# Mixing stage: norm factors spread inside a projection, gate logarithms in pairs, squares of the last heads ahead of a conversion

**Profile.** How to read it: one execution, slowest core, us unless ns; L and a number is a source line. 1 busy time by engine, 2 the same in 40 slices (tenths; PEclk the granted TensorE clock), 3 DMA queues, 4 the chain that set the end, 5 groups by cost and what they waited for, 6 DMA issues and landing times.

```text
span 2318.8 us, 29339 instructions
## 1 busy us (share of the span) xinstructions
PE 2230.3 (96%) x10442; PEld 1831.1 (79%) x10442; DVE 955.6 (41%) x1453; ACT 843.5 (36%) x1245; POOL 900.0 (39%) x379
## 2 busy tenths in 40 slices
PE   8999999999999999999989889999999989999999
PEld 6888886788786788888867668888887768888887
DVE  5222222453524522222235755555322885555500
ACT  5332323423423332333324534444322553444421
POOL 3444443322462344444432124444443104444453
PEclk9999999999999999999999879999999879999999
DMA  5333333212342233233331022323333102323332
GB/s 177 94 94 101 104 100 98 73 55 64 100 144 66 73 96 100 94 94 106 109 112 54 29 63 85 97 90 102 107 109 118 37 19 91 91 91 104 95 110 81
DMA packets 58686, 210.26 MB, mean 91 GB/s; under 512 B 6640, under 2 KB 7408, under 8 KB 58224
## 3 DMA queue, kind: packets, MB, share of 16 engines
q1 hardware_dynamic: 56736, 202.07, 28.9%
q10 hardware_dynamic: 1872, 7.10, 0.8%
HBM read 207.05 MB, written 2.10 MB: 90 GB/s over the span
## 4 chain that ended last, share of the span: by engine, by line
PE 74%; issue 13%; DVE 6%; POOL 6%; ACT 1%; DMA 0%; POOLq 0%; DVEq 0%; ACTq 0%
PE psum L216 22%; PE psum L217 22%; PE psum L218 22%; POOL w_lo L181 6%; PE psum L234 1%; PE psum L235 1%; PE psum L236 1%; DVE swa_s L2166 1%; PE psum L1247 1%; PE psum L1222 1%; DVE swa_most L2172 1%; PE psum L806 1%; DVE swa_s L2184 1%; PE psum L2004 0%; PE psum L802 0%
## 5 line engine op out<-in xcount | busy, mean ns | idle before, releaser
L181 POOL TENSOR_TENSOR w_lo<-w_raw,w_hi 128x1024 fp32r<-128x1024 f32 x375 | 899.8, 2406 | 1399.9 <-ACT w_hi L170 1399.7
L216 PE MATMUL psum<-x_hi,w_hi 128*128 128x512 f32 x1808 | 717.6, 397 | 20.8 <-DVE w_lo L188 9.6
L217 PE MATMUL psum<-x_lo,w_hi 128*128 128x512 f32 x1808 | 712.0, 394 | 0.0
L218 PE MATMUL psum<-x_hi,w_lo 128*128 128x512 f32 x1808 | 711.2, 393 | 0.0
L170 ACT ACTIVATE w_hi<-w_raw 128x1024 fp32r<-128x1024 f32 x379 | 394.1, 1053 | 610.5 <-PE psum L218 572.5
L216 PEld LDWEIGHTS psum<-x_hi,w_hi 128*128 128x128 f32 x1808 | 344.3, 190 | 96.7 <-DVE w_lo L188 9.6
L218 PEld LDWEIGHTS psum<-x_hi,w_lo 128*128 128x128 f32 x1808 | 343.7, 190 | 73.6
L217 PEld LDWEIGHTS psum<-x_lo,w_hi 128*128 128x128 f32 x1808 | 344.0, 190 | 72.1 <-issue 0.2
L256 DVE SCALAR_TENSOR_TENSOR x<-psum,x 128x512 f32<-128x512 f32 x64 | 44.3, 692 | 389.7 <-PE psum L218 389.7
L217 PE MATMUL psum<-ffn_hidden_lo,w_hi 128*128 128x512 f32 x352 | 137.0, 389 | 0.0
L218 PE MATMUL psum<-ffn_hidden_hi,w_lo 128*128 128x512 f32 x352 | 137.0, 389 | 0.0
(11 more groups left out here) (311 smaller groups left out, 2614.3 us busy)
## 6 DMA issues: line engine op xcount, KB each, us to landing
w_raw<-in_stream SPq DMA_DIRECT2D x379, 512.0 KB, 3.6
swa_bias<-in_swa_bias ACTq DMA_DIRECT2D x1, 2048.0 KB, 9.5
out<-x SPq DMA_DIRECT2D x8, 256.0 KB, 4.6
ab_bias<-in_ab_bias ACTq DMA_DIRECT2D x1, 1792.0 KB, 7.0
x<-in_x_in SPq DMA_DIRECT2D x4, 256.0 KB, 7.1
x<-in_x_in ACTq DMA_DIRECT2D x4, 256.0 KB, 7.0
xattn_mem<-in_mem ACTq DMA_DIRECT2D x1, 1024.0 KB, 4.8
mix_k_turned<-in_gate_w ACTq DMA_DIRECT2D x1, 256.0 KB, 3.6
```

The source lines that it names most:

```text
L181: pool.tensor_tensor(self.w_lo[:, split, :], self.w_raw[:, raw, :], self.w_hi[:, split, :].bitcast(F32), ALU.subtract).then_inc(self.w_lo_ ...
L216: pe.matmul(out, w_hi, hi[:, k0 + j, :], start=first and j == order[0], stop=False)
L217: pe.matmul(out, w_hi, lo[:, k0 + j, :], start=False, stop=False)
L218: mm = pe.matmul(out, w_lo, hi[:, k0 + j, :], start=False, stop=last and j == order[-1])
```

**Timings so far.**

| | us |
|---|---|
| median of 3 runs | 2314.94 |
| lowest, highest | 2314.53, 2321.07 |
| profiled execution, its own time | 2320.56 |
| span of the profile | 2318.8 |
| TensorE busy in the span | 2230.3 (96%) |
| VectorE busy | 955.6 (41%) |
| ScalarE busy | 843.5 (36%) |
| GpSimd busy | 900.0 (39%) |

**Computes.**

```python
x = x + 0.5 * swiglu(rms_norm(x, ffn1_norm), ...)
x = x + token_mixing(rms_norm(x, mix_norm), w_in, ...)      # the stage that changes
x = x + memory_cross_attention(rms_norm(x, xattn_norm), ...)
...

def rms_norm(x, g):
    xf = x.astype(jnp.float32)
    y = xf * lax.rsqrt(jnp.mean(xf * xf, axis=-1, keepdims=True) + EPS)
    return (y * g.astype(jnp.float32)).astype(x.dtype)

def gla_chunked(q, k, v, g):
    """Forward-direction gated linear attention, chunked form.
    q,k,g: (B,H,S,dk) float32 (g = log forget gate <= 0); v: (B,H,S,dv).
    S_t = diag(a_t) S_{t-1} + k_t^T v_t ;  o_t = q_t S_t."""
    b_, h_, s_, dk = q.shape
    dv = v.shape[-1]
    n = s_ // CHUNK
    q = q.reshape(b_, h_, n, CHUNK, dk)
    k = k.reshape(b_, h_, n, CHUNK, dk)
    v = v.reshape(b_, h_, n, CHUNK, dv)
    bcum = jnp.cumsum(g.reshape(b_, h_, n, CHUNK, dk), axis=3)
    b_last = bcum[:, :, :, -1:, :]
    q_in = q * jnp.exp(bcum)
    k_in = k * jnp.exp(-bcum)
    mask = jnp.tril(jnp.ones((CHUNK, CHUNK), dtype=bool))
    att = jnp.einsum('bhncd,bhnmd->bhncm', q_in, k_in)
    att = jnp.where(mask, att, 0.0)
    o_intra = jnp.einsum('bhncm,bhnmv->bhncv', att, v)
    k_st = k * jnp.exp(b_last - bcum)
    d_state = jnp.einsum('bhncd,bhncv->bhndv', k_st, v)
    decay = jnp.exp(b_last[:, :, :, 0, :])

    def step(state, inp):
        dec, ds = inp
        return dec[..., None] * state + ds, state

    init = jnp.zeros((b_, h_, dk, dv), jnp.float32)
    _, states = lax.scan(step, init, (jnp.moveaxis(decay, 2, 0), jnp.moveaxis(d_state, 2, 0)))
    states = jnp.moveaxis(states, 0, 2)
    o_inter = jnp.einsum('bhncd,bhndv->bhncv', q_in, states)
    return (o_intra + o_inter).reshape(b_, h_, s_, dv)

def low_rank_log_gate(z, w2, b2):
    zf = z.astype(jnp.float32) @ w2.astype(jnp.float32) + b2.astype(jnp.float32)
    lg = jax.nn.log_sigmoid(zf) / GATE_TAU
    bsz, s_ = z.shape[0], z.shape[1]
    return lg.reshape(bsz, s_, GLA_HEADS, GLA_DK).transpose(0, 2, 1, 3)

def token_mixing(h, w_in, gf_w, gf_b, gb_w, gb_b, gla_norm, conv_w, conv_b, w_out):
    bsz, s_, _ = h.shape
    proj = h @ w_in
    idx = np.cumsum(IN_SPLITS)[:-1].tolist()
    q, k, v, r, zf, zb, bg, cg, xv = jnp.split(proj, idx, axis=-1)
    qh = to_heads(q, GLA_HEADS).astype(jnp.float32) * (GLA_DK ** -0.5)
    kh = to_heads(k, GLA_HEADS).astype(jnp.float32)
    vh = to_heads(v, GLA_HEADS).astype(jnp.float32)
    g_fwd = low_rank_log_gate(zf, gf_w, gf_b)
    g_bwd = low_rank_log_gate(zb, gb_w, gb_b)
    o_fwd = gla_chunked(qh, kh, vh, g_fwd)
    flip = lambda t: jnp.flip(t, axis=2)
    o_bwd = flip(gla_chunked(flip(qh), flip(kh), flip(vh), flip(g_bwd)))
    o = o_fwd + o_bwd
    o = o * lax.rsqrt(jnp.mean(o * o, axis=-1, keepdims=True) + EPS)
    o = o * gla_norm.astype(jnp.float32).reshape(GLA_HEADS, 1, GLA_DV)
    o = o.transpose(0, 2, 1, 3).reshape(bsz, s_, GLA_VAL_W).astype(h.dtype)
    a_out = o * jax.nn.silu(r)
    u = cg * xv
    u_prev = jnp.pad(u[:, :-1], ((0, 0), (1, 0), (0, 0)))
    u_next = jnp.pad(u[:, 1:], ((0, 0), (0, 1), (0, 0)))
    conv = conv_w[0] * u_prev + conv_w[1] * u + conv_w[2] * u_next + conv_b
    c_out = bg * conv
    return jnp.concatenate([a_out, c_out], axis=-1) @ w_out
```

**Change tried.** The four transposes of the stage's norm factors run after three tiles of q0 and not after all eight; two memsets go ahead of the norm factors and z is read before the third memset. The gate logarithms work on two gates at a time, in other buffers, ordered by function (Abs, Exp, Ln), and without a wait for the first sums; v0's `ahead` goes before the first exponentials, and the first two gate sums go before k1 is read. At the end, the squares of heads 2 and 3 go ahead of the split at r3, their norm factors are spread after six tiles of r3, r3 is read after head 2 is finished, and head 2's rounding goes ahead of the last SiLU.

```diff
--- before.py
+++ after.py
@@ -217,6 +217,12 @@
             pe.matmul(out, w_hi, lo[:, k0 + j, :], start=False, stop=False)
             mm = pe.matmul(out, w_lo, hi[:, k0 + j, :], start=False, stop=last and j == order[-1])
         return mm.then_inc(self.units_done, 1) if done else mm
+
+    def products_around(self, out, u, hi, lo, at, between):
+
+        self.products(out, u, u, hi, lo, order=range(at), last=False, done=False)
+        between()
+        return self.products(out, u, u, hi, lo, order=range(at, UNIT_TILES), first=False)
 
     def token_products(self, outs, u, hi, lo, k_tiles, width, first, last):
 
@@ -696,6 +702,8 @@
             self.masks = sb("masks", [P, 2, P])
             self.z = self.o[:, 0, :]
 
+            self.gate_logs = (self.q_in, self.k_in)
+
             self.r = [self.k_in[:, 0, :], self.k_in[:, 1, :], self.q_in[:, 0, :], self.q_in[:, 1, :]]
             self.gate_w = self.k_turned[:].rearrange("p b f -> p (b f)")
             self.o_root, self.o_rstd = sb("o_root", [P, 4, 2 * TB]), sb("o_rstd", [P, 4, 2 * TB])
@@ -749,6 +757,9 @@
             c.products(take(name)[0:width, :], u, u, c.x_hi, c.x_lo, width=width,
                        x_needed=norm.split_n if name == "z" else None)
 
+        def project_around(name, at, between):
+            c.products_around(take(name), self.unit(name), c.x_hi, c.x_lo, at, between)
+
         def scores(s):
 
             d = s % 2
@@ -829,8 +840,7 @@
 
         project("z", 32)
         norm.tensor_stat()
-        project("q0")
-        norm.tensor_spread()
+        project_around("q0", 3, norm.tensor_spread)
         project("q1")
         pe.wait_ge(self.turn_read.sem, 1)
         pe.wait_ge(self.consts, 32)
@@ -867,29 +877,30 @@
         project("r2")
         stat(2)
         stat(3)
-        project("r3")
-        spread(2)
-        spread(3)
+
+        def spreads():
+            spread(2)
+            spread(3)
+        project_around("r3", 6, spreads)
         self.out.tensor(pe)
 
 
     def scalar(self, act):
         c, norm = self.c, self.norm
-        rows = (c.row_c, c.row_d)
         chain = self.scalar_steps
 
         def ahead(name):
             c.split_ahead(self.unit(name), self.unit(name))
 
-        def gate_log(g):
-
-            row = rows[g % 2]
-            act.wait_ge(self.gate_biased, g + 1)
-            if g >= 2:
-                act.wait_ge(self.gate_summed, g - 1)
-            chain.own(act, act.activation(row[:], self.cum[:, g, :], ACT.Abs))
-            chain.own(act, act.activation(row[:], row[:], ACT.Exp, scale=-1.0))
-            act.activation(row[:], row[:], ACT.Ln, bias=1.0).then_inc(self.gate_log, 1)
+        def gate_logs():
+
+            for n, log in enumerate(self.gate_logs):
+                act.wait_ge(self.gate_biased, 2 * n + 2)
+                chain.own(act, act.activation(log[:], self.cum[:, 2 * n:2 * n + 2, :], ACT.Abs))
+            for log in self.gate_logs:
+                chain.own(act, act.activation(log[:], log[:], ACT.Exp, scale=-1.0))
+            for log in self.gate_logs:
+                act.activation(log[:], log[:], ACT.Ln, bias=1.0).then_inc(self.gate_log, 1)
 
         def exps(s):
             p, d = s // 2, s % 2
@@ -928,11 +939,11 @@
         norm.scalar_root()
         for name in ("q0", "q1", "k0"):
             ahead(name)
-        for g in range(4):
-            gate_log(g)
-        ahead("k1")
+        gate_logs()
+        for name in ("k1", "v0"):
+            ahead(name)
         exps(0)
-        for name in ("v0", "v1", "v2", "v3"):
+        for name in ("v1", "v2", "v3"):
             ahead(name)
         for s in range(4):
             ahead(f"cg{s}")
@@ -956,14 +967,14 @@
         silu(1)
         upper(4, 0, self.o[:, 0, :], 5)
         upper(5, 1, self.o[:, 1, :], 6)
-        ahead("r3")
         squared(2)
         squared(3)
+        ahead("r3")
         stat_root(2)
         stat_root(3)
         silu(2)
+        upper(6, 2, self.o[:, 0, :], 7)
         silu(3)
-        upper(6, 2, self.o[:, 0, :], 7)
         upper(7, 3, self.o[:, 1, :], 8)
         self.out.scalar(act)
 
@@ -990,8 +1001,8 @@
 
         def gate_sum(g):
 
-            dve.wait_ge(self.gate_log, g + 1)
-            chain.own(dve, dve.scalar_tensor_tensor(x_row, self.cum[:, g, :], 0.0, (c.row_c, c.row_d)[g % 2][:],
+            dve.wait_ge(self.gate_log, g // 2 + 1)
+            chain.own(dve, dve.scalar_tensor_tensor(x_row, self.cum[:, g, :], 0.0, self.gate_logs[g // 2][:, g % 2, :],
                                                     ALU.min, ALU.subtract))
             if g < 2:
                 log_gate, out = x_row, self.cum[:, g, :]
@@ -1067,12 +1078,11 @@
                                               self.r[h], ALU.mult, ALU.mult), self.mixed_ready, 5 + h)
             lower(4 + h, h, self.o[:, h % 2, :])
 
-        norm.vector_rstd()
-
         chain.own(dve, dve.memset(c.root[:], 1.0))
         chain.own(dve, dve.memset(c.root[:].rearrange("p (n c) -> p n c", c=CHUNK)[:, :, 0:1], 0.0))
+        norm.vector_rstd()
+        take("z", self.z[0:32, :], c.rstd[0:32, :], 32)
         chain.own(dve, dve.memset(self.att[:], 0.0))
-        take("z", self.z[0:32, :], c.rstd[0:32, :], 32)
         take("q0", self.q[:, 0, :], c.rstd[:])
         take("q1", self.q[:, 1, :], c.rstd[:])
         for g in range(4):
@@ -1080,9 +1090,11 @@
             own(dve, dve.tensor_scalar(self.cum[:, g, :], c.bank(4 + g), c.column("gate_b", g), None, ALU.add),
                 self.gate_biased, g + 1)
         take("k0", self.k[:, 0, :], c.rstd[:])
+        gate_sum(0)
+        gate_sum(1)
         take("k1", self.k[:, 1, :], c.rstd[:])
-        for g in range(4):
-            gate_sum(g)
+        gate_sum(2)
+        gate_sum(3)
         prepare(0)
         dve.wait_ge(c.units_done, self.unit("v3") + 1)
         for b in range(TB):
@@ -1124,10 +1136,10 @@
         take("r2", self.r[2], c.rstd[:])
         rstd(2)
         rstd(3)
-        take("r3", self.r[3], c.rstd[:])
         normed(2)
         normed(3)
         finish(2)
+        take("r3", self.r[3], c.rstd[:])
         finish(3)
         self.out.vector(dve)
```

**Effect.** The kernel now needs 1.1% less time.

| | before | after |
|---|---|---|
| median, us | 2318.0 (4 runs, 2314.53 to 2321.07) | 2290.4 (4 runs, 2290.25 to 2295.94) |
| span of the profile, us | 2318.8 | 2288.4 |
| TensorE busy, us | 2230.3 | 2207.7 |
| mean granted clock | 0.971 | 0.981 |

The ratio is 0.9889, with a 95% interval of 0.9871 to 0.9907: 1.1% faster, by more than was forecast.

The account below looks back on a forecast made before the run. TensorE, 96% busy, was taken to bound the kernel, so only its idle time and half-speed stretches could be won. 6.3 + 7.8 + 1.7 + 1.3 = 17.1 us gave 2298.0 us, between 2294.5 and 2302.5.

Parts of the forecast that it names:

- 4.6 us before the projection q1: Mixing stage: TensorE's wait until VectorE has read z goes; with 1.7 us of lower clock behind it, 6.3 us.
- 5.2 us before the value unit v2: Mixing stage: TensorE's wait for v2's late split goes; with 2.6 us of lower clock behind it, 7.8 us.
- 1.7 us before the statistics of the last heads: Mixing stage: TensorE's wait goes, since the squares can be done before r2 ends; 1.7 us.
- the sum's account of the lower clock: 1.2 GHz stretches after the three waits lose 1.7, 2.6 and 2.6 us; the last was counted half, 1.3 us.
- two stretches at 1.2 GHz behind small matmuls: Mixing stage: the dip behind the gate matmuls stays, and small matmuls bring one without a wait; no gain counted.
- half of another: Slow stretch after the last heads' squares: it may stay, so half was counted, 1.3 us.
- outside the stage, where the prediction expected nothing: Rest of the kernel: nothing else lies on the path, so no gain was counted there.
- that last wait at about 1 us: End of the mixing stage: the last tile of the output projection still waits about 1 us.
- v2's split near 403 us instead of 425: ScalarE: six gate logarithm operations, about 6.2 us plus two loads, bring v2's split near 403; TensorE needs it near 418.
- The 1.2 GHz stretches behind the waits: Mixing stage: 1.7 us after q1's wait and 2.6 us after v2's go, and half of the last, 1.3 us.
- the one behind the gate matmuls: Mixing stage: the clock dip behind the gate matmuls stays; no gain counted.
- the one behind the first statistics: Mixing stage: the 3.5 us at 0.52, named as a stretch following small matmuls without a wait; no gain counted.

Follow-up runs that it names:

- the head of the stage changed alone: Kernel before, changed only so: norm factors spread after three tiles of q0, two memsets go ahead, z read before the third; 2308.8 us, ratio 0.9961.

**Why the prediction was too small.**

The prediction gave 2298.0 us, with 2294.5 us as its lower end; 2290.4 us was measured. It named three waits of TensorE in the mixing stage: 4.6 us before the projection q1, until VectorE has read z behind the norm factors and a memset; 5.2 us before the value unit v2, split too late behind the gate logarithms; 1.7 us before the statistics of the last heads, whose squares stood behind a conversion. What bounds the kernel, where these came from and what the change does to them were right. The step that failed is the sum's account of the lower clock: it counted nothing for two stretches at 1.2 GHz behind small matmuls (3.4 us), counted half of another and left out the small matmuls inside it (2.1 us). A smaller part of the miss lies outside the stage, where the prediction expected nothing.

- **The waits, forecast 4.6 + 5.2 + 1.7 = 11.5 us, measured 11.7 us.** Each part of the change, done alone, removed its own wait and left the other two. The trace after shows one wait of TensorE in the stage, 0.9 us for the last mixed tile, where there were four with 12.6 us. The forecast had that last wait at about 1 us.
- **The gate logarithms, forecast: v2's split near 403 us instead of 425.** It starts at 402.2. Six operations of 1024 columns with two table loads replace twelve of 512 with eight loads and a wait for the first sums, and TensorE no longer waits for it. With this part alone the 5.2 us wait was gone.
- **The 1.2 GHz stretches behind the waits, forecast 1.7 + 2.6 us, and half of the last 2.6: too small by about 2.1 us.** The first two are gone, as forecast. The one behind the last squares went whole (2.6 us and not 1.3), and the sixteen small matmuls inside it were forecast at no gain at all; they run from 2.70 us in 1.84 us. With the end of the stage changed alone, the stage was 5.3 us shorter, and these terms were all in it; the clock's moments agreed with those before.
- **The stretches behind small matmuls without a wait: forecast to stay, gone.** The prediction said in so many words that the one behind the gate matmuls (four matmuls with 32 rows that compute the gates) stays, and it named the one behind the first statistics as what small matmuls bring without a wait, and counted nothing for it. Before, they cost 1.7 us each; after, neither is there. This is the largest miss, 3.4 of the 5.7 us by which the stage (22.8 us measured, 17.1 forecast) was misjudged.

The main cause of the measured outcome is that TensorE's waits in the mixing stage are gone, 11.7 us. The other part is 11.1 us that five stretches of half clock had cost, together 22.8 us in the two traces: 4.3 us behind the two long waits, 3.4 us at the last squares, 3.4 us behind small matmuls. Of the 11.1, the forecast had 5.6. The two traced runs differ by 30.4 us in all (spans of 2318.8 and 2288.4), more than the 25.7 us that the ratio 0.9889 makes of 2318 us, so the pair of traces is somewhat kinder to the change than the timed runs.

Why the two stretches behind small matmuls went, although the change does not touch these matmuls, is shown, as far as single traces can, for one of them. They need no wait to appear. With eight extra full-size matmuls in the kernel after, 1.8 us and no wait, the stretch behind the first statistics (the sums of squares of heads 0 and 1) was there (granted clock 0.51 over 3.5 us), the one behind the gate matmuls was not. With thirteen, 3.0 us, both were there (0.51 and 0.51), and the stage was 6.1 us longer for 3.0 us of added work. So a run of small matmuls can be followed by half clock without a wait, and the same run is followed by it or not, depending on when it falls.

What the clock does at a given moment of the kernel differs between runs as well. In the first layer, whose code is the same in all, the first matmul at full clock starts at 14.87 us in the trace before and at 13.19 us in the trace after, at 14.89 with eight extra matmuls and at 14.81 with thirteen. This sorts the comparisons:

- **Behind the first statistics: displaced by the new gate logarithms.** Before and with the gate logarithms changed alone (14.87 and 14.72 us), the stretch is there and then gone. With the head of the stage changed alone and in the kernel after (13.12 and 13.19), again there and then gone. In both pairs the matmuls had come some 8 us earlier.
- **Behind the gate matmuls: open.** The traces that have it with the old head (before, the gate logarithms alone, the end alone) rise at 14.7 to 14.9 us, and those that lost it with the new head and nothing added (the head alone, after) at 13.1 and 13.2. So the edit and the run are not separated for these 1.7 us. With eight and thirteen extra matmuls (14.89 and 14.81) it was absent and then present, 1.0 us of displacement apart.
- **Behind the last squares: gone with the end of the stage alone** (14.87 and 14.76 us). Yet with the gate logarithms changed alone the wait of 1.7 us stood as before and had no low stretch behind it, so the wait does not by itself bring one.

That the change won the stretches behind small matmuls is luck: with eight or thirteen more matmuls ahead of them, one or both were back. The timed runs were mostly as good as the traced one: three of four of the kernel after took 2290.25 to 2290.45 us, the fourth 2295.94, and with the eight extra matmuls three of four took 2295.21 to 2295.95, 5.4 us more by the medians for 1.8 us of added work. The 11.7 us of waits are not luck, nor are the stretches behind the waits of 4.6 and 5.2 us, which followed their wait in each of the traces that still had it (three and three).

The Trainium skill, "TensorE: Matmul & The Clock Gate", Part 1, says the slow part of a kernel differs between runs of the same kernel, because the chip's monitor does not start with the kernel. The traces agree, in the moments of the first rise above, and so do the times: the kernel before took 2311.70 to 2322.85 us in 16 runs, at a mean granted clock of 0.978 to 0.971.

About 3 us of the outcome by the ratio (25.7 less 22.8), and 7.6 us by the two traces (30.4 less 22.8), lie outside the mixing stage, whose code is all that the change touches. Of the 7.6, 0.8 us lie ahead of the stage (it starts at 372.93 us before and at 372.12 after): the clock's first rise came 1.7 us earlier, and at half clock for that long about 0.8 us of work are lost. In the traces, the time from the stage's end to the kernel's end was 1733.4 us before (2318.8 less 585.38) and 1726.7 us after (2288.4 less 561.74). It was 1727.4 us with eight extra matmuls (2293.4 less 566.00) and 1735.5 us with thirteen (2304.1 less 568.57), in code that is the same. The low stretches of the later stages, which have small matmuls and waits of their own, fall differently from one kernel to the next. How much of it belongs to the kernel and how much to the single run was not separated.

**What to carry to other kernels.**

Where the matrix engine is busy 96% of the time, its waits can still be worth more than their length: here the two long ones, 9.8 us, had 4.3 us of clock loss behind them, which went with them. Read the granted clock in short stretches, list the low ones, and ask of each whether a wait stands ahead of it or only small matmuls. Here those behind the waits of 4.6 and 5.2 us could be counted whole; those behind small matmuls belong in the range, and not in the sum, since another edit, or another run, can bring them back or take them away. Before a low stretch of one trace is set against another trace, compare where the clock first rises in code that both share. A conversion that feeds the bottleneck engine belongs ahead of work whose tables must be loaded, and pairing the work by function saves most of those loads (here two in place of eight).

**What was unexpected in the hardware.**

TensorE's clock fell to half inside an unbroken run of 32-row matmuls, while the records show the engine busy (0.50 granted from 394.9 to 398.3 us with the gate matmuls issued twice). A run of 3.7 us of them had no low stretch behind it with 0 or 8 extra matmuls ahead of it, and one with 13, though the traces with 8 and 13 have their clock's first rise within 0.1 us of each other.

VectorE's gate sums became slower where they now meet GpSimd's subtraction of a weight unit. VectorE in the kernel after:

```profile
402.20 1.23 DVE L1011 TENSOR_TENSOR_SCAN mix_cum<-root,row_a 128x512 f32<-128x512 f32 x1
403.46 2.83 DVE L1005 SCALAR_TENSOR_TENSOR row_a<-mix_cum,mix_q_in 128x512 f32<-128x512 f32 x1
406.32 3.30 DVE L1011 TENSOR_TENSOR_SCAN mix_cum<-root,row_a 128x512 f32<-128x512 f32 x1
```

GpSimd in the same stretch:

```profile
403.33 5.21 POOL L181 TENSOR_TENSOR w_lo<-w_raw,w_hi 128x1024 fp32r<-128x1024 f32 x2 [9.87 <-ACT w_hi L170]
```

The same two operations took 0.69 and 1.22 us at 411.11 to 414.3 us, where GpSimd was idle. Here it cost TensorE nothing, since no TensorE wait appears behind them. The Trainium skill, "GPSIMD Engine Reference", section 8 (Key points), has GpSimd's interfaces to SBUF shared with VectorE, with contention when a VectorE operation has two SBUF inputs; both of these do, and the trace agrees.
